# Operands 64 bytes apart in SBUF, and evacuations moved from VectorE to ScalarE, in a two-layer mixer and expert kernel

### What is the reference?

```python
def token_mixer(x, ...):
    h = x @ w_in                                   # 1024 -> 6656 columns
    q, k, v, g, xp, xr, yr, gl = jnp.split(h, cuts, axis=-1)
    branches = (retention(q, k, v, g, cos, sin),   # rope, decay masks, norm
                pool_branch(xp, pool_w, pool_scale),
                rglru_branch(xr, yr, ...))         # conv of 4 taps, gates, scan
    gates = jax.nn.sigmoid(gl.reshape(B, S, 3, D) + gate_b)
    merged = sum(gates[:, :, b] * (branches[b] @ w_branch[b]) for b in range(3))
    return merged @ w_out

# rglru_branch: the causal convolution
conv = conv_b
for k in range(4):
    conv = conv + jnp.pad(xr, ((0, 0), (k, 0), (0, 0)))[:, :S] * conv_w[k]

def moe_ffn(x2, ...):                              # 64 experts, top 8 a token
    scores = sigmoid(x2 @ router_w); ...           # group-limited choice
    y[e] = (silu(xb @ w1[e]) * (xb @ w3[e])) @ w2[e] * weight
    return shared + routed

for l in range(2):
    x = layer_norm(ALPHA * x + token_mixer(x, ...), ln1_g[l], ln1_b[l])
    x = layer_norm(ALPHA * x + moe_ffn(x, ...), ln2_g[l], ln2_b[l])
```

### Which lines change?

ScalarE, not VectorE, copies the six mixing chunks from PSUM to `mix`. The layer loops of VectorE and GpSimd and the inner loops over q and k chunks (ScalarE, VectorE) become straight programs; GpSimd computes the logarithm series only in the first layer. The last tap of the convolution goes behind the first q piece. The high part of the second token tile is made in two halves, the first of them earlier. Tiles are placed at a chosen rest modulo 256 bytes: `xs_hi`, `xs_lo`, `br_hi` and `br_lo` at one rest X; the weight slots, and with them `whi`, `wlo` and `raw`, at X + 64; `pick` at X - 64 with its rows padded from 224 to 256 columns; `pick_t` 64 bytes past the rest of `y_hi` and `y_lo`; what follows `pick_t`, `m_ht` among it, 64 bytes past the rest of the slots.

```diff
--- before.py
+++ after.py
@@ -125,17 +125,18 @@
           sh_w1, sh_w3, sh_w2, ln2_g, ln2_b, out):
     with ExitStack() as ctx:
 
-        place = [(nc.sbuf_base + 127) // 128 * 128]
+        place = [(nc.sbuf_base + 31) // 32 * 32]
 
         def at(name, shape, dt, offset):
             return nc.alloc_sbuf_tensor_at(name, [P] + shape, dt, offset=offset)
 
         def keep(name, shape, dt=F32):
             t = at(name, shape, dt, place[0])
-            place[0] += (int(np.prod(shape)) * 4 + 127) // 128 * 128
+            place[0] += (int(np.prod(shape)) * 4 + 31) // 32 * 32
             return t
 
         x_tok = keep("x_tok", [T, D])
+        X_REST = place[0] % 256
         xs_hi = keep("xs_hi", [KD, S], R32)
         xs_lo = keep("xs_lo", [KD, S], R32)
         tab = keep("tab", [TAB_KEPT])
@@ -152,8 +153,12 @@
         eps = keep("eps", [2])
         rounds_i = keep("rounds_i", [1], I32)
 
+        def skip_to(rest):
+            place[0] += (rest - place[0]) % 256
+
         UNIT = H * S * 4
         slot_at, slots = [], []
+        skip_to(X_REST + 64)
         for i in range(SLOTS):
             slot_at.append(place[0])
             slots.append(keep(f"weights{i}", [2, 2, KD * FE]))
@@ -199,6 +204,7 @@
         pool_b = at("pool_b", [H, S], F32, place[0] - UNIT)
         merged = keep("merged", [4, 2 * S])
         one_a2 = at("one_a2", [H, S], F32, place[0] - 2 * UNIT)
+        skip_to(X_REST)
         br_hi = keep("br_hi", [2, KB, S], R32)
         br_lo = keep("br_lo", [2, KB, S], R32)
         tmp1 = keep("tmp1", [2 * S])
@@ -213,7 +219,7 @@
         place[0] = r3
         y2_hi = at("y2_hi", [4, 512], R32, slot_at[0])
         y2_lo = at("y2_lo", [4, 512], R32, slot_at[0] + 2 * UNIT)
-        pick_t2 = at("pick_t2", [2, S], R32, slot_at[0] + 4 * UNIT)
+        pick_t2 = at("pick_t2", [2, S], R32, slot_at[0] + 4 * UNIT + 64)
         xt = at("xt", [KD, S], F32, place[0])
         xg = keep("xg", [KD, QUAD, SPAN])
         y_place = place[0]
@@ -221,8 +227,10 @@
         y_lo = keep("y_lo", [4, 512], R32)
         shared_h = at("shared_h", [2, S], F32, y_place)
         shw2 = at("shw2", [2, D], F32, y_place + 2 * UNIT)
-        pick = keep("pick", [T, QUAD, CAP], R32)
+        skip_to(X_REST - 64)
+        pick = keep("pick", [T, S], R32)[:, :, 0:QUAD * CAP].rearrange("p t (e c) -> p t e c", c=CAP)
         pick_w = keep("pick_w", [T, QUAD, SPAN])
+        skip_to(y_place + 64)
         pick_t = keep("pick_t", [2, S], R32)
         m_sg = keep("m_sg", [2, 2 * P])
         m_t = keep("m_t", [2, 2 * P])
...
@@ -896,6 +904,11 @@
                 act.wait_ge(used.sem, used(l, a + 1 - RING + n * i))
                 copy_hi(whi[:, s], raw[:, s]).then_inc(hi_done.sem, 1)
 
+            def mix_out(l, c):
+
+                act.wait_ge(used.sem, used(l, 2 * c + 2))
+                nc.scalar.activation(mix[:, c], bank[c % 2][:, :], ACT.Copy).then_inc(evac.sem, 1)
+
             act.dma_start(pos_i[0:1, :], positions.unsqueeze(0)).then_inc(pos_in, 16)
             act.dma_start(lam_rows[0:DEPTH * H, :], rg_lambda.rearrange("l (n c) -> (l n) c", c=P)).then_inc(lam_in, 16)
             act.wait_ge(lam_neg, 1)
@@ -911,16 +924,17 @@
                     act.wait_ge(xt_ps.sem, xt_ps(l, kk + 1))
                     copy_hi(xs_hi[:, 2 * kk:2 * kk + 2].rearrange("p k s -> p (k s)"), bank[4 + kk][:, :]).then_inc(xs_hi_done.sem, 1)
                 for a in range(1, 10):
+                    if a >= 5 and a % 2 == 1:
+                        mix_out(l, (a - 5) // 2)
                     hi_part(l, a)
                     if a == 8:
                         act.wait_ge(rope, 10)
                         for part in range(2):
                             nc.scalar.activation(rope_cs[:, part], turned[:, part], ACT.Sin).then_inc(rope_act.sem, 1)
-                for a in range(10, 14):
+                for a in range(10, 22):
+                    if a in (11, 13, 15):
+                        mix_out(l, (a - 5) // 2)
                     hi_part(l, a)
-                with act.Fori(0, 2) as i:
-                    for u in range(4):
-                        hi_part(l, P_QK + 2 + u, 4, i)
 
                 act.wait_ge(par_ready.sem, par_ready(l, 3))
                 act.wait_ge(ri_ps.sem, ri_ps(l, 1))
@@ -1004,9 +1018,9 @@
                 for a in range(3, 8):
                     hi_part(l, P_OUT + a)
 
-                def token_hi(t):
-                    copy_hi(xs_hi[:].rearrange("p k s -> p (k s)")[:, t * D:(t + 1) * D].rearrange("p (k q) -> p k q", k=KD),
-                            x_tok[:, t].rearrange("p (q k) -> p k q", k=KD)).then_inc(tok_hi.sem, 1)
+                def token_hi(t, k):
+                    copy_hi(xs_hi[:].rearrange("p k s -> p (k s)")[:, t * D:(t + 1) * D].rearrange("p (k q) -> p k q", k=KD)[:, k],
+                            x_tok[:, t].rearrange("p (q k) -> p k q", k=KD)[:, k]).then_inc(tok_hi.sem, 1)
 
                 act.wait_ge(ln.sem, ln(l, 4))
                 nc.scalar.activation(sd[:, 0:1], mv[:, 0, 1:2], ACT.Sqrt, bias=eps[:, 0:1]).then_inc(ln_sd.sem, 1)
...
@@ -1119,12 +1134,13 @@
             pool.sem_inc(lo_even.sem, lo_even.credit)
             quads = pool.alloc_register("quads_before")
             pool.reg_mov(quads, 0)
-            with pool.Fori(0, DEPTH) as l:
+            for l in range(DEPTH):
                 pool.wait_ge(ln.sem, ln(l, 0))
                 lo_first(pool, g, l, 1)
                 for part in range(4):
                     lo_part(pool, g, l, 2 * part + 2)
-                    log_series(l, part)
+                    if l == 0:
+                        log_series(part)
                 count = [0]
 
                 def step(ins):
@@ -1137,7 +1153,8 @@
                 pool.wait_ge(evac.sem, evac(l, 2))
                 step(g.tensor_tensor(pooled[:, :, 1:], xp[:, :, 1:], xp[:, :, :-1], ALU.add))
                 lo_part(pool, g, l, 10)
-                log_series(l, 4)
+                if l == 0:
+                    log_series(4)
                 step(g.tensor_copy(pooled[:, :, 0:1], xp[:, :, 0:1]))
                 step(g.tensor_tensor(pool_b[:, 1:, 2:], pooled[:, 1:, 2:], pooled[:, 1:, :-2], ALU.add))
                 step(g.tensor_copy(pool_b[:, 1:, 0:2], pooled[:, 1:, 0:2]))
...
@@ -1304,7 +1321,7 @@
 
             fours = dve.alloc_register("fours_before")
             dve.reg_mov(fours, 0)
-            with dve.Fori(0, DEPTH) as l:
+            for l in range(DEPTH):
                 lo_first(dve, v_, l, 0)
                 for kk in range(4):
                     dve.wait_ge(xs_hi_done.sem, xs_hi_done(l, kk + 1))
@@ -1315,8 +1332,6 @@
 
                 for u in range(4):
                     lo(l, 2 * u + 3)
-                    dve.wait_ge(used.sem, used(l, 2 * u + 2))
-                    v_.tensor_copy(mix[:, u], bank[u % 2][:, :]).then_inc(evac.sem, 1)
                     if u == 1:
                         dve.wait_ge(rows_ps.sem, rows_ps(l, 1))
                         v_.tensor_copy(parl[:, 0:PAR_ROWS], bank[3][:, 0:PAR_ROWS]).then_inc(par_ready.sem, 1)
@@ -1337,28 +1352,28 @@
                     lo(l, 11 + 2 * u)
                     if u == 0:
                         conv_tap(0)
-                    dve.wait_ge(used.sem, used(l, 8 + 2 * u + 2))
-                    v_.tensor_copy(mix[:, 4 + u], bank[u][:, :]).then_inc(evac.sem, 1)
-                    for k in ((1,), (2, 3))[u]:
+                    for k in (1, 2)[u:u + 1]:
                         conv_tap(k)
 
-                dve.wait_ge(softplus.sem, softplus(l, 20))
-                v_.tensor_scalar(parl[:, SP8:SP8 + H], lam_t[:, 2, bass.ds(l * H, H)], RG_C, None, ALU.mult).then_inc(par_ready.sem, 1)
-                v_.tensor_scalar(parl[:, NSP8:NSP8 + H], lam_t[:, 2, bass.ds(l * H, H)], -RG_C, None, ALU.mult).then_inc(par_ready.sem, 1)
+                dve.wait_ge(softplus.sem, softplus(0, 20))
+                v_.tensor_scalar(parl[:, SP8:SP8 + H], lam_t[:, 2, l * H:(l + 1) * H], RG_C, None, ALU.mult).then_inc(par_ready.sem, 1)
+                v_.tensor_scalar(parl[:, NSP8:NSP8 + H], lam_t[:, 2, l * H:(l + 1) * H], -RG_C, None, ALU.mult).then_inc(par_ready.sem, 1)
                 wait_alone(dve, rope_act, l, 2)
-                with dve.Fori(0, 2) as i:
-                    for u in range(2):
-                        lo(l, P_QK + 2 * u + 3, 4, i)
-                        dve.wait_ge(used.sem, used(l, P_QK + 2 * u + 2 + 4 * i))
-                        dve.wait_ge(roped.sem, roped(l, u + 2 * i))
-                        b3 = bank[u][:, :].rearrange("p (h s) -> p h s", h=2)
-                        t1, t2 = tmp1[:].rearrange("p (h s) -> p h s", h=2), tmp2[:].rearrange("p (h s) -> p h s", h=2)
-                        v_.tensor_tensor(t1, b3, rope_cs[:, 0].unsqueeze(1).to_broadcast([P, 2, S]), ALU.mult).then_inc(rope_m.sem, 1)
-                        v_.tensor_tensor(t2[0:64], b3[64:128], rope_cs[0:64, 1].unsqueeze(1).to_broadcast([64, 2, S]), ALU.mult).then_inc(rope_m.sem, 1)
```

(37 more changed lines are left out.)

### What did one profiled run look like?

One profiled execution on the slowest core, in us unless ns is written; L12 is line 12 of the kernel. 1 busy time (PEld: TensorE's weight loads), 2 busy tenths in 40 slices (PEclk: granted clock), 3 DMA queues, 4 the chain that ended last, 5 costly groups with the idle time before them and its releaser, 6 DMA issues.

```text
span 1465.2 us, 22881 instructions
## 1 busy us (share of the span) xinstructions
PE 1442.4 (98%) x8733; PEld 943.2 (64%) x8733; DVE 593.5 (41%) x973; ACT 418.2 (29%) x614; POOL 275.7 (19%) x214
## 2 busy tenths in 40 slices
PE   9999999999999999999999999999999999999997
PEld 8999998444544454455499999984454445444543
DVE  5867347222232223223358773472222222322234
ACT  4375453111121122112243754531112111211121
POOL 5654442000000000000066544410000000000000
PEclk9999999999999999999999999999999999999999
DMA  8566775899999999999766667668999999999994
GB/s 289 190 208 219 241 238 206 345 405 420 421 422 422 422 422 421 422 422 420 280 220 219 216 199 249 200 255 344 422 421 421 422 422 422 422 422 422 420 421 180
DMA packets 131636, 496.57 MB, mean 339 GB/s; under 512 B 6129, under 2 KB 74986, under 8 KB 81898
## 3 DMA queue, kind: packets, MB, share of 16 engines
q1 hardware_dynamic: 131544, 495.60, 85.9%
q10 hardware_dynamic: 18, 0.01, 0.0%
HBM read 494.53 MB, written 1.05 MB: 338 GB/s over the span
## 4 chain that ended last, share of the span: by engine, by line
PE 84%; issue 7%; POOL 5%; DVE 3%; POOLq 0%; ACT 0%; DVEq 0%
PE bank L781 30%; PE bank L791 15%; PE bank L815 8%; PE bank L763 8%; PE bank L491 6%; PE bank L493 6%; PE bank L492 6%; POOL wlo L343 2%; PE bank L747 1%; PE bank L801 1%; PE bank L806 1%; POOL pooled L1155 1%; POOL lam_t L1112 0%; POOL lam_t L1111 0%; DVE x_tok L1287 0%
## 5 line engine op out<-in xcount | busy, mean ns | idle before, releaser
L781 PE MATMUL bank<-weights,xg 128*64 128x512 f32 x2048 | 445.0, 593 | 0.0
L781 PEld LDWEIGHTS bank<-weights,xg 128*64 128x64 f32 x2048 | 146.9, 137 | 291.5 <-issue 291.2
L791 PE MATMUL bank<-weights,m_ht 128*64 128x512 f32 x1024 | 227.2, 596 | 0.7 <-ACT m_ht L1046 0.7
L491 PE MATMUL bank<-xs_hi,wlo 128*128 128x256 f32 x768 | 219.6, 286 | 8.3 <-DVE wlo L343 4.8
L492 PE MATMUL bank<-xs_lo,whi 128*128 128x256 f32 x768 | 218.2, 284 | 0.0
L493 PE MATMUL bank<-xs_hi,whi 128*128 128x256 f32 x768 | 218.1, 284 | 0.0
L343 POOL TENSOR_TENSOR wlo<-raw,whi 128x1024 fp32r<-128x1024 f32 x70 | 174.8, 2499 | 190.1 <-ACT whi L890 187.0
L890 ACT ACTIVATE whi<-raw 128x1024 fp32r<-128x1024 f32 x144 | 150.5, 1060 | 174.4 <-PE bank L493 135.2
L1189 POOL TENSOR_TENSOR pick_w<-pick,weight 128x224 f32<-128x224 f32 x64 | 34.5, 560 | 848.9 <-PE bank L806 832.2
L1617 DVE TENSOR_TENSOR m_t<-bank,m_sg 128x256 f32<-128x256 f32 x64 | 27.2, 425 | 356.2 <-ACT m_sg L1042 356.2
L1612 DVE SCALAR_TENSOR_TENSOR y_lo<-bank,slot_gate,y_hi 128x512 fp32r<-128x512 f32 x128 | 96.1, 751 | 165.8 <-ACT y_hi L1050 165.8
(11 more groups left out here) (246 smaller groups left out, 1639.9 us busy)
## 6 DMA issues: line engine op xcount, KB each, us to landing
weights<-in_exp_w_dram SPq DMA_DIRECT2D x192, 2048.0 KB, 18.4
raw<-in_w_in_dram SPq DMA_DIRECT2D x104, 512.0 KB, 4.7
raw<-in_w_branch_dram SPq DMA_DIRECT2D x24, 512.0 KB, 4.1
raw<-in_w_out_dram SPq DMA_DIRECT2D x16, 512.0 KB, 3.8
shw<-in_sh_w_dram SPq DMA_DIRECT2D x6, 1024.0 KB, 5.2
lnp<-in_ln_g_dram SPq DMA_DIRECT2D x4, 512.0 KB, 7.6
lnp<-in_ln_b_dram SPq DMA_DIRECT2D x4, 512.0 KB, 9.1
tab<-in_tables_dram SPq DMA_DIRECT2D x2, 766.0 KB, 7.2
```

The source lines that it names most:

```text
L491: nc.tensor.matmul(o, a_lo, b_hi, start=start, stop=False, skip_group_check=True)
L781: mm = nc.tensor.matmul(bank[UP_BANK[X]][64 * e:64 * e + 64, :], xg[:, k, 2 * X + e], slots[n % SLOTS][:, :, e, k * FE:(k + 1) * FE], star ...
L791: mm = nc.tensor.matmul(bank[Y_BANK[i]][64 * e:64 * e + 64, :], m_ht[:, X, j, 64 * e:64 * e + 64], slots[n % SLOTS][:, X, e, j * D + half ...
```

### How fast was the old version?

| what | before |
|---|---|
| median of 3 runs | 1465.45 us |
| profiled execution | 1466.98 us, span 1465.2 us |
| TensorE busy | 1442.4 us (98%), 8733 matmuls |
| TensorE weight load busy | 943.2 us (64%) |
| VectorE busy | 593.5 us (41%) |
| ScalarE busy | 418.2 us (29%) |
| GpSimd busy | 275.7 us (19%) |
| mixer matmuls (L491, L492, L493) | 768 each, 128 x 256 |
| TensorE waiting for another engine, largest | 4.8 us in 3 waits (L491 for VectorE's `wlo`) |

### What was predicted before the run?

The prediction took the token mixer to be bound by TensorE and summed 1465.5 - 23 (mixer matmuls) - 3 (moves between engines) - 2 (expert stage) = 1437.5 us; it predicted 1438 us, range 1426 to 1464.

### Did it help?

Run time went down by 0.82%.

The changed kernel takes 1453.56 us (median of 4 executions, 1452.86 to 1457.52) where the kernel before takes 1466.31 us (1465.1 to 1470.14): a ratio of 0.9918 with a 95% interval of 0.9897 to 0.9938. It is 12.8 us faster, less than half of the 28 us that were forecast. A second comparison of the same two kernels gave 1452.85 against 1467.21 us, ratio 0.9897 (0.9877 to 0.9917). The profiled execution took 1457.52 us, the slowest of its four; its span is 1455.7 us.

A forecast was written before the change was run, and what follows sets the result against it.

The forecast's parts named there:

- pay 12 ns a matmul, and 10 of them go: Token mixer: stationary load and moving stream meet in SBUF, costing 12 ns a matmul; 64 bytes apart removes 10.
- The lower bound of 107 ns: Mixer matmuls: 256 columns could pass in 107 ns, from expert matmuls of 512 columns at 214.5 ns.
- 2304 matmuls by 10 ns make 23 us, all on the path: Mixer: the saving counts in full, 23 us, because everything after the mixer waits for it.
- The moves between engines give 3 us: ScalarE's evacuation and the later tap may save 3 us over both layers.
- the straight programs only as a risk: Program code written out twice for two engines, with the later ScalarE evacuation, might cost more than it saves.
- The expert stage will not follow: Expert stage: gather and sum matmuls get shorter, but TensorE then waits for weight DMA; 2 us for both layers.
- The strongest way to the other side: Mixer's 12 ns are fixed, the 23 us never come, evacuation and code cost more; about 1470 us; slower 0.07.

### Why was the prediction right in direction and wrong in size?

**What made the kernel faster.** Two parts, nearly equal within the noise. The changed schedule with the old addresses took 1459.94 us against 1467.32 us: 7.4 us. The new addresses with the old schedule took 1459.4 us: 7.9 us. The forecast had 3 us for the first and 23 us for the second.

**The triples (the three matmuls of a product) pay 12 ns a matmul, and 10 of them go: the direction right, the size wrong.** This is the term that failed: 2304 matmuls by 10 ns, 23 us, where the addresses alone brought 7.9. Before, the mixer's matmuls of 256 columns started 120.0 ns apart; with the addresses 64 bytes apart it was 117.8 or 113.3 ns. The cost does depend on the address: with the old addresses and the new schedule every settled interval was 120.0 ns. But 2.2 or 6.7 ns went, not 10.

The lower bound of 107 ns was half the 214.5 ns of an expert matmul of 512 columns. That is not the pace of one stream. The expert matmuls load only 64 stationary columns and run in pairs beside each other, as their weight loads show: two load together, and the next two 0.43 us later.

```profile
500.02 0.14 PEld L781 LDWEIGHTS bank<-weights,xg 128*64 128x64 f32 x2 [0.29 <-issue]
500.45 0.14 PEld L781 LDWEIGHTS bank<-weights,xg 128*64 128x64 f32 x2 [0.28 <-issue]
```

By luck the figure is right all the same. In the w_out stage (the mixer's last product) of the kernel before, matmuls of 512 columns that load 128 start every 227 ns (ten intervals, 2.27 us):

```profile
229.08 0.39 PE L492 MATMUL bank<-wlo,br_hi 128*128 128x512 f32 x1
...
231.35 0.39 PE L493 MATMUL bank<-whi,br_hi 128*128 128x512 f32 x1
```

That is 107 ns more than the 120 for 256 columns, so 0.42 ns a column, and both shapes pay the same 13 ns over their columns. What the bound left out is that loading 128 stationary columns may have a bound of its own. The trace of before hints at it: the matmuls of the gather, which collects the experts' tokens, with only 224 columns, would start every 107 ns by that sum (an estimate), and start every 111.6, with every placement tried (30 intervals, 3.35 us):

```profile
339.89 0.27 PE L763 MATMUL bank<-pick,xs_hi 128*128 128x224 f32 x1
...
343.24 0.28 PE L763 MATMUL bank<-pick,xs_hi 128*128 128x224 f32 x1
```

The Trainium skill, "TensorE: Matmul & The Clock Gate", section "LDWEIGHTS (loading the stationary operand)", has a load take columns / 1.2 ns, which makes an estimate of 107 ns for 128. The gather's 111.6 ns lies just above that; that it is the same bound which keeps the mixer at 113.3 is argued, not shown. Shown is only that placing the operands 0, 32, 64 or 128 bytes apart never brought it lower. With 32 and 128 bytes between them the kernel took 1459.38 and 1459.86 us, no better than the schedule with the old addresses: 512-column matmuls lost what those of 256 gained.

**"2304 matmuls by 10 ns make 23 us, all on the path": wrong in both halves.** The trace of before has 3072 mixer matmuls of 256 columns; the 2304 leave out those of v and those on the branches' `br_hi` and `br_lo`. That would have made the forecast larger. But 960 of the 3072, the 480 in which each layer begins, earn next to nothing: with the new schedule they took 59.03 us in the first layer at 120.0 ns an interval and 58.95 us at 113.3, where TensorE waited 2.7 us for a `wlo` of GpSimd; in the second layer it was 58.2 us with the old addresses and 57.4 to 58.3 with the new. TensorE does not set the pace there. The gain lies in the 1056 matmuls of a layer between them and w_out: 2.5 us a layer with 117.8 ns in the gates stage (the twelve gate and branch chunks, 648 matmuls in one stream), 5.4 us with 113.3.

**The interval is one of two, and what picks it stays open.** The same program with the same addresses held 113.3 ns through one gates stage in two profiled executions (1453.42 and 1454.54 us) and in none in two others (1457.52 and 1456.9 us). The addresses with the old schedule held it in both stages in one profile (1457.9 us) and in neither in another (1463.21 us). Such a stage at the shorter interval saves 2.9 us, so two stages explain up to 5.8 of the 8 us over which the new kernel's executions spread, and may be why its gain is 12.8 us in one comparison and 14.4 in another; the executions that were not profiled cannot be read for it. The interval never changed inside an unbroken stream, which fits that a stage's restart settles it. Chance is not shown: most stretches repeated their value in all four profiles, and the profiles that differ in a whole gates stage come from two chips, as far as the chip is on record. The chip was not tested against it.

**The moves between engines give 3 us: the mechanism right, one term left out.** ScalarE's evacuation, the later tap and the earlier token halves together gave 3.3 us (1463.28 us without them, 1459.94 us with them). The wait was on the path named: TensorE waited 2.2 us for a `wlo` that stood behind 7.5 us of convolution taps on VectorE, and its granted clock then fell to the lower level for 3.4 us. Four of the eight tap instructions now stand behind that `wlo`, and with the new schedule alone the wait is 0.2 us; a 0.6 us wait at the next step is new. The forecast had the straight programs only as a risk, and they alone gave 4.0 us: 1463.28 against 1467.32 us. At the jump back to the second layer VectorE stood for 1.98 us with nothing to wait for, and TensorE's second start hangs on VectorE's first subtractions. GpSimd's logarithm series, computed once instead of twice in the same run, was not separated from this. Writing the program out cost nothing that any trace shows.

**"The expert stage will not follow": right in outcome, wrong in reason.** The forecast was that the gather and sum matmuls get shorter and TensorE then waits for the weights, for a gain of 2 us. They did not get shorter. The gather stayed at 111.6 ns, the sum's matmuls of 512 columns went from 230 to 233 ns, and a step of four experts from 29.07 to 29.12 us. The stage lost 0.7 us a layer, and TensorE never had to wait for a weight. The w_out matmuls, also of 512 columns, went from 227 to between 229 and 233 ns: the placement that helps 256 columns hurts 512. The weights are ahead of TensorE's need by a microsecond or so in the traces of both kernels, as forecast; no run used that lead up, so what lies beyond it is untested.

**The strongest way to the other side**, a fixed cost of loading 128 columns whatever the address, is about half of what was found: of the 13 ns over the 107, at least 6 stayed at every address tried.

### What carries over to other kernels?

Look for the bound of the whole instruction pair before taking an overhead as removable: a row of the same trace with as many stationary but fewer moving columns hints at how low the interval can go. Count a saving only for the matmuls where TensorE sets the pace: where it is fed just in time, faster matmuls turned into waits. Distances between operands are worth a try where many matmuls of one shape follow each other, but by shape: here 64 bytes helped 256 columns, did nothing for 224 and cost 512 columns 1 to 3%. One profile of a kernel is not enough for such an effect, nor, by these traces, are two from one chip. And look at what stands ahead of the one instruction that feeds the busiest engine, the last jump of a long loop included.

### What did the runs show of the hardware that was not expected?

- An unbroken stream of fp32r matmuls (128 stationary, 256 moving columns) with operands 64 bytes apart runs at 113.3 or 117.8 ns a matmul, at full granted clock, from one program (in profiles from two chips); with operands at the same rest modulo 256 it was 120.0 ns in every settled stretch.
- Matmuls of 512 columns (128 stationary) start every 227 ns at the same rest in the w_out stage, every 229 to 233 ns at 64 bytes, 232 at 128, 233 at 32. Those of 224 columns start every 111.6 ns at any of these distances.
- At the end of a long loop body VectorE stood for 1.98 us; written out straight, it did not.
